# Hymba encoder block: attention outputs made transposed and turned back, and the pass table from a product of its own

## The diff under test

The product with the values now holds the values in the array and streams the transposed probabilities of all 256 queries, so that the output of a pair comes out transposed (head dimension on the partitions, two heads in two halves of them). ScalarE copies it to SBUF (`oT`), TensorE turns it back in two transposes after the projection piece, and VectorE scales it as before, now after its copy of the turned probabilities. One of the four products of the last projection piece moves behind the last turning of the probabilities. The first 128 tokens of the residual stream are turned while the last output products are still being added. The table of pass counts gets its own product right beside the running sum, and is copied to `tab` ahead of VectorE's other routing steps. A Sigmoid of no use is put ahead of ScalarE's first expert rows.

```diff
@@ -193,7 +193,9 @@
         bu = cst[0:E, C_COSA:C_COSA + F]
         fgain = cst[:, C_COSA:C_COSA + D]
         wo_flat = wout_a[:, :, :].rearrange("p k n -> p (k n)")
-        bg = sb("bg", [E, F])[:, :]
+        spare = sb("spare", [P, F])
+        bg = spare[0:E, :]
+        oT = spare[:, 0:SEQ]
         bd = bg.rearrange("e (j n) -> e j n", j=2)
         ss = sb("ss", [P, 16])
         ms = sb("ms", [P, 16])
@@ -212,6 +214,7 @@
         m8 = sb("m8", [P, TC, 8])
         nv0 = sb("nv0", [P, TC])
         den = sb("den", [P, TC])
+        blank = sb("blank", [P, TC])
         rden = sb("rden", [P, TC])
         npass = sb("npass", [E, MOST + 1])
         cum = sb("cum", [E, 2])
@@ -331,6 +334,7 @@
         prob_turned = sem("prob_turned")
         probTa_ready, probTb_ready = sem("probTa_ready"), sem("probTb_ready")
         pv_done = sem("pv_done")
+        oT_ready, o_turned = sem("oT_ready"), sem("o_turned")
         ri_ready = sem("ri_ready")
         o_ready = sem("o_ready")
         ident_in = sem("ident_in")
@@ -565,7 +569,14 @@
                         act.wait_ge(sq_done, 2 + 2 * half + c)
                     sum_squares(o[:, c, half * 512:(half + 1) * 512], part2[:, :], 2 + 2 * half + c)
 
+            def outputs_out(i):
+
+                act.wait_ge(pv_done, i + 1)
+                act.activation(oT, banks[O_BANK[i % 2]][:, 0:SEQ], ACT.Copy).then_inc(oT_ready, 1)
+
             for i in range(len(PAIRS)):
+                if i >= 1:
+                    outputs_out(i - 1)
                 if i == A_PAIRS:
                     qk_copy(5)
                     qk_copy(6)
@@ -581,6 +592,7 @@
                     qk_copy(3)
                     qk_copy(4)
 
+            outputs_out(len(PAIRS) - 1)
             squares_of_outputs(1)
             act.dma_start(bu, b_up[0]).then_inc(bu_in, 16)
             act.dma_start(bg, b_gate[0]).then_inc(bg_in, 16)
@@ -612,6 +624,7 @@
                 act.wait_ge(gathered, n)
                 act.activation(in_twos_out(xrow), in_twos(banks[X_BANK][:, 0:256]), ACT.Copy).then_inc(xrow_ready, 1)
 
+            act.activation(blank[:, :], nv0[:, :], ACT.Sigmoid)
             rows_out(1)
             act.wait_ge(tab_ready, 1)
             passes = act.value_load(tab[0:1, E:1 + E], min_val=1, max_val=MAX_PASSES)
@@ -733,29 +746,37 @@
             def weigh_values(i):
                 if i >= 2:
                     pe.wait_ge(o_ready, i - 1)
-                for j, h in enumerate(PAIRS[i]):
-                    pe.wait_ge(probTa_ready if j == 0 else probTb_ready, i + 1)
-                    vh = h // GROUP_A if h < HEADS_A else KV_A + h - HEADS_A
-                    for c in range(TC):
-                        for kc in range(TC):
-                            last = pe.matmul(banks[O_BANK[i % 2]][:, c * P + j * HD:c * P + (j + 1) * HD],
-                                             probT[:, j, kc, c * P:(c + 1) * P], vv[:, kc, vh * HD:(vh + 1) * HD],
-                                             start=(kc == 0), stop=(kc == TC - 1))
+                pe.wait_ge(probTa_ready, i + 1)
+                pe.wait_ge(probTb_ready, i + 1)
+                for kc in range(TC):
+                    for j, h in enumerate(PAIRS[i]):
+                        vh = h // GROUP_A if h < HEADS_A else KV_A + h - HEADS_A
+                        last = pe.matmul(banks[O_BANK[i % 2]][j * HD:(j + 1) * HD, 0:SEQ], vv[:, kc, vh * HD:(vh + 1) * HD],
+                                         probT[:, j, kc, :], start=(kc == 0), stop=(kc == TC - 1))
                 last.then_inc(pv_done, 1)
 
-            def project_out(half, i):
+            def turn_outputs(i):
+
+                pe.wait_ge(oT_ready, i + 1)
+                for c in range(TC):
+                    last = pe.transpose(banks[O_BANK[i % 2]][:, SEQ + c * P:SEQ + (c + 1) * P], oT[:, c * P:(c + 1) * P],
+                                        ident)
+                last.then_inc(o_turned, 1)
+
+            def project_out(half, i, chunks=range(4)):
 
                 c, n = i // 2, i % 2
                 if half == 0 and i >= 2:
                     pe.wait_ge(x1_ready, i - 1)
-                for k in range(4 * half, 4 * half + 4):
+                for k in range(4 * half + chunks[0], 4 * half + chunks[-1] + 1):
                     pe.wait_ge(hT_ready, 4 + k // 2 + 1)
                     if i == 0:
                         pe.wait_ge(wout_in[k // 2], 16)
                     last = pe.matmul(banks[(OPA_BANK, OPB_BANK)[half][i]][:, :], hT[:, k, c * P:(c + 1) * P],
                                      (wout_a[:, k] if k < KC - 2 else wout_b[:, k - KC + 2])[:, n * 512:(n + 1) * 512],
                                      start=(k % 4 == 0), stop=(k % 4 == 3))
-                last.then_inc(oproj_done, 1)
+                if chunks[-1] == 3:
+                    last.then_inc(oproj_done, 1)
 
 
             for i in range(A_PAIRS):
@@ -763,6 +784,8 @@
                 if i >= 1:
                     weigh_values(i - 1)
                 project(6 + i)
+                if i >= 1:
+                    turn_outputs(i - 1)
                 turn_probs(i)
                 if i == A_PAIRS - 2:
                     pe.wait_ge(rope_ready, 6)
@@ -772,6 +795,7 @@
             pe.wait_ge(rope_ready, 8)
             turn_pairs(kr, (1, 2), 1)
             turn_pairs(kr, (3, 4), 2)
+            turn_outputs(A_PAIRS - 1)
             pe.wait_ge(o_ready, A_PAIRS)
             pe.wait_ge(qkT_ready, 7)
             turn_rows(o, (1, 2), range(0, 4))
@@ -780,9 +804,15 @@
                 scores(i)
                 if i > A_PAIRS:
                     weigh_values(i - 1)
-                project_out(0, i - A_PAIRS)
+                last_pair = i == len(PAIRS) - 1
+                project_out(0, i - A_PAIRS, range(3) if last_pair else range(4))
+                if i > A_PAIRS:
+                    turn_outputs(i - 1)
                 turn_probs(i)
+                if last_pair:
+                    project_out(0, 3, range(3, 4))
             weigh_values(len(PAIRS) - 1)
+            turn_outputs(len(PAIRS) - 1)
             pe.wait_ge(o_ready, len(PAIRS))
             pe.wait_ge(x1_ready, 3)
             turn_rows(o, (1, 3), range(4, 8))
@@ -790,8 +820,14 @@
                 project_out(1, i)
 
 
+            pe.wait_ge(x1_ready, 6)
+            for k in range(KC):
+                pe.transpose(banks[k // 2][:, k % 2 * SEQ:k % 2 * SEQ + P], acc[:, 0, k * P:(k + 1) * P], ident)
             pe.wait_ge(x1_ready, 8)
-            turn_rows(acc, (0, 1, 2, 3))
+            for j in range(4):
+                for k in (2 * j, 2 * j + 1):
+                    last = pe.transpose(banks[j][:, k % 2 * SEQ + P:k % 2 * SEQ + 2 * P], acc[:, 1, k * P:(k + 1) * P], ident)
+                last.then_inc(x_turned, 1)
             pe.wait_ge(wr_ready, 1)
             for j in range(4):
                 if j % 2:
@@ -834,7 +870,8 @@
 
             gather(1)
             pe.wait_ge(r_step, R_NPASS)
-            pe.matmul(banks[2][0:E, 0:1], tri_in, npass[:, MOST:MOST + 1], start=True, stop=True).then_inc(cum_done, 1)
+            pe.matmul(banks[2][0:E, 0:1], tri_in, npass[:, MOST:MOST + 1], start=True, stop=True)
+            pe.matmul(banks[2][0:1, E:2 * E], npass[:, MOST:MOST + 1], tri_in, start=True, stop=True).then_inc(cum_done, 1)
 
             def turn_routes():
 
@@ -848,8 +885,6 @@
             def picks():
 
                 pe.wait_ge(r_step, R_PICK)
-                pe.matmul(banks[3][0:1, 0:1], ones[0:1, 0:1], ones[0:1, 0:1], start=True, stop=True)
-                pe.matmul(banks[3][0:1, 1:1 + E], cum[:, 0:1], ident[0:E, 0:E], start=True, stop=True)
                 pe.matmul(banks[3][:, 128:128 + TABLE], ones[0:E, :], ohz[:, :], start=True, stop=True)
                 for c in range(TC):
                     for j in range(2):
@@ -1098,10 +1133,10 @@
                 dve.wait_ge(prob_ready, 2 * i + 2)
                 dve.reciprocal(ri[:, :, heads], rs[:, :, heads]).then_inc(ri_ready, 1)
                 dve.wait_ge(ri_ready, i + 1)
-                dve.wait_ge(pv_done, i + 1)
+                dve.wait_ge(o_turned, i + 1)
                 for c in range(TC):
                     last = dve.tensor_tensor(by_head(o[:, c, :])[:, heads, :],
-                                             by_head(banks[O_BANK[i % 2]][:, c * P:(c + 1) * P]),
+                                             by_head(banks[O_BANK[i % 2]][:, SEQ + c * P:SEQ + (c + 1) * P]),
                                              ri[:, c, heads].unsqueeze(2).broadcast_to([P, 2, HD]), ALU.mult)
                 last.then_inc(o_ready, 1)
 
@@ -1123,8 +1158,6 @@
                     scaled_rows(4, (1, 2), 2 * KC, (0, 2))
                 row_max(i, 0)
                 row_max(i, 1)
-                if i >= 1 and i != A_PAIRS:
-                    outputs_of(i - 1)
                 dve.wait_ge(prob_turned, 2 * i + 1)
                 if i >= 1:
                     dve.wait_ge(pv_done, i)
@@ -1132,7 +1165,9 @@
```

(6 more changed lines are left out.)

## What the kernel has to compute

```python
hn = rms_norm(x, attn_norm[l])
qa, ka, va, qb, kb, vb = jnp.split(hn @ w_in[l], SPLIT_POINTS, axis=-1)
...
oa = grid_attention(qa, ka, va)      # softmax(q k^T / 8) v, 8 heads over 2 key/value heads
ob = dilated_attention(qb, kb, vb)   # 8 heads, three dilated windows, merged by their softmax sums
mix = jnp.concatenate([rms_norm(oa, out_norm_a[l]), rms_norm(ob, out_norm_b[l])], axis=-1)
x = x + mix @ w_out[l]
hf = rms_norm(x, ffn_norm[l])
# router: top 4 of 32, softmax over the four
# for each expert, over the tokens routed to it:
#   g = min(xb @ w_gate[e] + b_gate[e], 7);  u = clip(xb @ w_up[e] + b_up[e], -7, 7)
#   y = ((u + 1) * g * sigmoid(1.702 * g)) @ w_down[e] + b_down[e]
x = x + y
return rms_norm(x, final_norm)
```

## Baseline

| | |
|---|---|
| time, median of 3 runs | 1087.97 us (1085.31 to 1089.04) |
| profiled execution | 1086.84 us, span 1085.0 us |
| TensorE (PE) busy | 912.4 us, 84% of the span |
| VectorE (DVE), ScalarE (ACT) busy | 226.7 us, 283.5 us |
| DMA | 421.21 MB, mean 388 GB/s |
| DMA rate in fortieths 4 to 8 of the span (27 us each) | 155, 88, 199, 385, 422 GB/s |
| granted clock of TensorE in 156 to 158 us | 0.50 |
| the same in 100 to 152 us | 1.00 |

### One profiled run, no edit

How to read it: one execution, slowest core, us unless ns; L and a number is a source line. 1 busy time by engine, 2 the same in 40 slices (tenths; PEclk the granted TensorE clock), 3 DMA queues, 4 the chain that set the end, 5 groups by cost and what they waited for, 6 DMA issues and landing times.

```text
span 1085.0 us, 17265 instructions
## 1 busy us (share of the span) xinstructions
PE 912.4 (84%) x6801; PEld 365.9 (34%) x6801; DVE 226.7 (21%) x670; ACT 283.5 (26%) x456; POOL 14.3 (1%) x36
## 2 busy tenths in 40 slices
PE   7999999999996996666679999998788675665997
PEld 4556553333331331122123333333233121111332
DVE  3245432122221111111112221122112110011222
ACT  1223233323321321111113333233223111111232
POOL 1200000000000000000000000000000000000000
PEclk9999989999997997878899999999899878788899
DMA  9963259999999999999999999999999999999995
GB/s 321 409 279 155 88 199 385 422 419 421 421 421 421 421 421 421 421 421 420 421 422 421 420 422 421 422 420 422 422 420 421 422 420 421 422 420 422 421 420 220
DMA packets 64384, 421.21 MB, mean 388 GB/s; under 512 B 8012, under 2 KB 9192, under 8 KB 15176
## 3 DMA queue, kind: packets, MB, share of 16 engines
q1 hardware_dynamic: 62656, 419.80, 93.9%
q10 hardware_dynamic: 1672, 0.62, 0.2%
HBM read 419.35 MB, written 1.05 MB: 387 GB/s over the span
## 4 chain that ended last, share of the span: by engine, by line
PE 41%; DMA 30%; SPq 19%; ACT 5%; DVE 3%; issue 2%; DVEq 0%; ACTq 0%; POOL 0%
DMA ring<-w_up 25%; SPq L388 19%; PE bank L886 16%; PE bank L902 9%; PE bank L689 4%; ACT L624 3%; DMA ring<-w_down 3%; DMA wout_a<-w_up 2%; PE bank L831 2%; PE sums L689 2%; PE bank L755 1%; PE sums L755 1%; DVE wout_a L1256 1%; DVE wout_a L1259 1%; ACT wout_a L624 1%
## 5 line engine op out<-in xcount | busy, mean ns | idle before, releaser
L886 PE MATMUL bank<-ring,wout_a 128*32 128x512 f32 x2792 | 399.3, 666 | 130.1 <-DMA ring<-w_up 109.3
L886 PEld LDWEIGHTS bank<-ring,wout_a 128*32 128x32 f32 x2792 | 116.6, 117 | 396.4 <-issue 394.2
L902 PE MATMUL bank<-ring,wout_a 128*32 128x512 f32 x1424 | 167.3, 600 | 19.4 <-DVE wout_a L1259 14.2
L1247 DVE TENSOR_TENSOR wout_a<-bank,qT_a 128x512 f32<-128x512 f32 x48 | 33.2, 692 | 699.2 <-PE bank L915 699.2
L621 ACT ACTIVATE wout_a<-bank 128x512 f32<-128x512 f32 x48 | 28.7, 597 | 428.9 <-PE bank L886 428.9
L932 PE MATMUL sums<-wout_a 64*128 64x512 f32 x384 | 95.4, 615 | 0.8 <-ACT wout_a L628 0.8
L902 PEld LDWEIGHTS bank<-ring,wout_a 128*32 128x32 f32 x1424 | 48.9, 110 | 104.2 <-issue 63.9
L628 ACT ACTIVATE wout_a<-bank 128x512 f32<-128x512 f32 x48 | 28.7, 598 | 191.8 <-PE bank L902 191.8
L621 ACT ACT_TABLE_LOAD x48 | 61.6, 1283 | 8.1 <-DVE tab L1219 7.2
L624 ACT ACT_TABLE_LOAD x48 | 61.6, 1283 | 0.9
L831 PE MATMUL bank<-xs,wout_a 128*32 128x256 f32 x784 | 57.3, 406 | 0.7 <-DVE wout_a L1181 0.7
(11 more groups left out here) (183 smaller groups left out, 560.8 us busy)
## 6 DMA issues: line engine op xcount, KB each, us to landing
ring<-w_gate SPq DMA_DIRECT2D x128, 1024.0 KB, 26.6
ring<-w_down SPq DMA_DIRECT2D x117, 1024.0 KB, 26.1
ring<-w_up SPq DMA_DIRECT2D x105, 1024.0 KB, 26.9
acc<-w_up SPq DMA_DIRECT2D x12, 1024.0 KB, 26.9
wout_a<-w_up SPq DMA_DIRECT2D x11, 1024.0 KB, 27.0
ring<-w_in SPq DMA_DIRECT2D x9, 1024.0 KB, 14.3
wout_a<-w_down SPq DMA_DIRECT2D x6, 1024.0 KB, 25.6
acc<-w_down SPq DMA_DIRECT2D x5, 1024.0 KB, 26.7
```

Source lines behind the costliest of these rows:

```text
L886: last = pe.matmul(banks[ROWS_BANK][q * SLOTS:(q + 1) * SLOTS, :], x_k, unit(e, 2 * j + side)[:, at:at + 512], start=(k == 0), stop=(k == ...
L902: last = pe.matmul(banks[Y_BANK][q * SLOTS:(q + 1) * SLOTS, :], act_t[:, act_at(k):act_at(k) + SLOTS], unit(e, u)[:, at:at + 512], start=( ...
L1247: dve.tensor_tensor(gu.rearrange("p (b s) -> p b s", s=SLOTS), banks[TURNED_BANK][:, :].rearrange("p (b s) -> p b s", s=SLOTS), bias_e[:, ...
```

## Timing with the edit

Run time stayed within half a per cent, down by 0.21%.

The changed kernel takes 1085.35 us (median of 12 runs, 1082.08 to 1088.3), the kernel before 1087.2 us beside it (12 runs): ratio 0.9979, 95% interval 0.9969 to 0.9988. It is faster by 0.2%, some 2 us of the 9 that were forecast, and the interval leaves out 1. The profiled execution has a span of 1085.5 us, the one of before 1085.0.

The account below looks back on a forecast made before the run. The weight stream was taken to set the time from the first expert to nearly the end, so earlier starts count fully: 5.2 + 0.4 + 0.3 + 3 = 8.9 us off 1088, predicting 1079 us, range 1075 to 1083.5.

Parts of the forecast that it names:

- The failed step: Weight stream from first expert on: bytes fixed, so an earlier start of its unbroken part ends the kernel equally earlier.
- A DMA share of 1.01: Expert passes: sign, at 421 GB/s, that the weight stream sets the time even where TensorE is 98% busy.
- The table ahead of the other routing steps: Routing, 160 to 164 us: earlier table sends unit 22 out about 3 us earlier, gap about 1 us; 3 us gained.
- The values held still: Attention value product: 1.84 us falls to 0.8 to 0.9, transposes add 0.25; 0.7 a pair, 5.2 over seven pairs.
- the forecast's strongest way to 1089 us: Attention: halves don't overlap, value product takes 1.7 us, scores wait 0.5 us a pair; 1089 us; slower given 0.02.
- the moved product: Last projection piece, in the attention's last pair: the product moved there fills a wait of 0.4 us.
- The early turning and the filled waits: After attention: early turning worth 0.3 us, ScalarE's square and copies then setting the pace; filled wait worth 0.4 us.
- The Sigmoid: Expert passes: worth nothing, as the table load in a pass ends with the clamp it waits beside.

## Looking back

### Why the prediction was wrong

It forecast 8.9 us off 1088, to 1079 us (1075 to 1083.5), and a clearly faster kernel; the kernel is faster by 1.9 us, at 1085.35. The direction held, the size and the range did not.

**The main cause.** Of the 7 us that are missing, some 4 are a stall of TensorE. It stood still for 4.00 us at the passage from expert 0 to expert 1 and then worked at half clock (granted clock 0.50) for some 3 us. The branch over expert 0's further passes took 5.50 us, against 0.37 us before. This follows from where the branch lies in the program, not from the work: the changed kernel with 96 idle instructions more on TensorE, all else alike, has a branch of 0.37 us and took 1081.17 us, and the kernel before, moved by 158 such instructions so that its branch lies as in the changed kernel, has one of 6.18 us and took 1092.34 us instead of 1087.99. Both ways the stall is worth some 4 us. Without the stall the change's 1081.17 us lie inside the forecast range, though still above the 1079. What the branch waits for is read from the DMA packets, and no run removed the fetch itself: in each of the four profiled executions with a long branch a packet of instructions comes inside the branch, which ends 1.5 us after the packet has landed; in the four with a short branch the corresponding packet landed 7.3 to 10.7 us ahead of it. The trace doesn't say which engine's code a packet holds; that it is TensorE's follows from its coming late or early with the place of TensorE's code. The Trainium skill, "Runtime: NRT & Kernel Launch", section "Instruction fetch mechanics", says that code is fetched in blocks of 16 KiB (256 instructions) ahead of the sequencer, and that a taken branch whose target isn't in the current window "forces a DMA fetch of the target page before execution can continue". The traces agree: the branch began at 171.8 us, and the one packet of instructions comes between 174.8 and 175.8 us. They add that a small lead doesn't do: with the changed kernel moved by 18 instructions the branch still took 4.42 us.

**The failed step: "the bytes are fixed, so the kernel ends earlier by what its unbroken part starts earlier, and TensorE's last passes follow the landing units and shift with it".** The stream is unbroken only as long as places come free. Expert 2 has three passes of 14.8 us, 44 us on TensorE, and holds its places until the third; in the kernel before, SyncE issued the first w_gate unit into them at 226.16 us, only just in time. A DMA share of 1.01 between 600 and 700 us was read as a sign that TensorE matters nowhere, when at 226 us the two were level to about 1.2 us. After the change the stream started 6.3 us earlier (issue at 156.64 instead of 162.95 us), TensorE freed the places 1.85 us later (228.01 instead of 226.16 us), and the stream stood dry for some 7 us from 219 us on. The whole lead was spent as waiting.

**The sum as it came out in the profiled executions.** Expert 0's down products start 3.97 us earlier. The passage to expert 1 and the passes up to the release take 58.95 us instead of 53.13, 5.8 us more: 4.0 for the stall and some 1.7 for the lower clock behind it. The release comes 1.85 us later. From there to the end it takes 857.5 instead of 858.8 us, as the stream has no arrears of its own any more: 1.3 us back. That is +0.5 us, and the spans are 1085.0 and 1085.5 us. (That execution took 1088.11 us, at the slow end of its kernel's 1082.08 to 1088.3. Two executions of the changed kernel were profiled, with a branch of 5.50 and of 6.05 us; whether those near 1082 us had a stall isn't shown.)

**The table ahead of the other routing steps, forecast at 3 us.** The mechanism was right: the table is written 8.2 us earlier, and unit 22 goes out 2.60 us after TensorE's first expert product and not 5.62, the 3 us that were forecast. But the stream's gap there shrinks only from 3.9 us (160 to 166 us before) to 2.4 us (154 to 160 us after), and not to about 1. And the term was too large, since only the stream's arrears against TensorE's release count, about 1.2 us. With the table made late again in the changed kernel that was moved by 96 instructions, the time rose from 1081.17 to 1082.93 us, though the two intervals against the kernel before overlap; in the kernel before, the early table alone gave 1085.12 instead of 1087.99 us, with an interval of 0.1 to 5 us. How much of that 2.9 is scatter stays open.

**The values held still, forecast at 0.7 us a pair.** Right in kind, too large: the product fell from 1.84 to 1.01 us, not to 0.8 to 0.9, and the transposes add 0.22 us, which leaves 0.61 us a pair. The two 64-wide halves do overlap, so the forecast's strongest way to 1089 us, that they don't, did not come about. When the last half of the output projection starts, the changed kernel is 4.3 us ahead (125.16 against 129.42 us), but 0.6 us of that it had before its first value product (58.05 against 58.68 us), where nothing was changed. So the attention gave 3.6 us, where the forecast had 5.6 with the moved product. The last grid pair saved least: TensorE waited 0.78 us for ScalarE ahead of its value product.

**The early turning and the filled waits.** With them the logits' products start 4.8 us earlier (143.46 against 148.22 us), 0.5 us more than the attention alone gave. Then the clock took 0.9 us back: TensorE's keep-busy products at 146.04 us took 2.07 us, where they had taken 1.16, because the granted clock had fallen to 0.50 by 146 us, about 3 us earlier against the work than before.

**The Sigmoid, forecast as worth nothing.** No run tried it alone, so its worth in time is read from the traces: a pass did not get shorter. But it does something: it removes ScalarE's table loads from the expert passes, 96 of 1.28 us or 123 us, while ScalarE's busy time falls by 119 us, as it copies the attention outputs now. A pass still takes 14.8 us, since the second load had run beside VectorE's bias and clamp, which now set the same instant. ScalarE's table loads in the passes, before (busy us, ns of one | idle ahead):

```profile
L621 ACT ACT_TABLE_LOAD x48 | 61.6, 1283 | 8.1 <-DVE tab L1219 7.2
L624 ACT ACT_TABLE_LOAD x48 | 61.6, 1283 | 0.9
```

and after, the one that the Sigmoid itself makes, ahead of the loop (ns min/median/max, start us):

```profile
L627 ACT ACT_TABLE_LOAD  x1: 1283/1283/1283, 148.5 to 148.5; - x1
```

### What to carry to other kernels

A DMA stream at full rate behind a ring proves nothing about its neighbours: look for the longest hold of a place, and for how nearly the queue is empty when the next issue comes, before giving a stage's gain to the end. When a program with large bodies and runtime branches changes its instruction count, read the durations of its branches in both traces: a branch over 271 instructions took 4.4 to 6.2 us here for its place alone. Try a shifted copy of the kernel before judging the change.

### What was not expected of the hardware

- A taken branch over 271 instructions took 0.37 to 0.46 us in four kernels and 4.42 to 6.18 us in the other four executions, by the place of the code, while the DMA engines were full of weights. Each long one ended 1.5 us after a packet of 16384 bytes of instructions had landed.
- TensorE's granted clock was 1.00 while it stood still for 4 us and fell to 0.50 about a microsecond after it began again (0.58 in 179 to 180 us, 0.50 in the two after), so the passage cost 5.8 us more than before and not 4.
- One activation ahead of a loop changed 96 table loads inside it into none.
